# Output stage of a hybrid decoder layer: the values matmul moved behind both halves of an output block, the block's square ahead of the denominators

## What was changed

Two calls move. On TensorE the values matmul of a unit stands behind both halves of block 2u+1 instead of between them. On ScalarE the square of block 2u+1, with its Ln and Exp, stands ahead of the unit's three denominator instructions instead of behind them.

```diff
@@ scalar_program
                     score_exp(n, u, 0)
                     score_exp(n, u, 1)
                     out_square(n - 1, 2 * u)
+                    out_square(n - 1, 2 * u + 1)
                     den_inverse(n, u)
-                    out_square(n - 1, 2 * u + 1)
                     if u == 1:
                         decay_rows(n, 1)
@@ tensor_program
                     out_half(n - 1, 2 * u, 1)
                     scores(n, u, 1)
                     out_half(n - 1, 2 * u + 1, 0)
+                    out_half(n - 1, 2 * u + 1, 1)
                     values(n, u)
-                    out_half(n - 1, 2 * u + 1, 1)
                 y_out(n, 0)
```

## The program it belongs to

```python
h = rmsnorm(x, g_pre[i]);  proj = h @ w_in[i]          # (B, 2048, 1024) -> 2 * 1024
val, gate = proj[..., :MIX_W], proj[..., MIX_W:]
y_pool = pool_mixer(u_pool, ...)                       # causal window means, 384 channels
y_ssm = s5_mixer(u_ssm, ...)                           # diagonal state space, gelu, GLU, 384 channels
y_att = memory_attention(q, mem, ...)                  # 4 heads of 64, 256 memory tokens
y = jnp.concatenate([y_pool, y_ssm, y_att], axis=-1) * jax.nn.silu(gate)
out = y @ w_out[i]
x = x + rmsnorm(out, g_post[i])
```

## The kernel as it stood

| | before |
|---|---|
| time, median of 3 runs | 1088.65 us (1088.3 to 1089.18) |
| profiled execution: time, span of the slowest core | 1089.5 us, 1087.8 us |
| spans of the 8 cores | 1078.3 to 1087.8 us |
| granted TensorE clock, means of the cores | 0.955 to 0.965 |
| busy: PE, DVE, ACT, POOL | 88%, 73%, 61%, 30% |
| L1490 PE, output matmuls 128x512 | 208.8 us, x868, mean 383 ns |
| L456 ACT, square of an output block | 64.8 us, x64, mean 1013 ns |
| L818 DVE, norm of an output block | 82.1 us, x64, mean 1283 ns, 46.6 us idle before, most behind ACT L463 |

### One profiled run, no edit

How to read it: one execution, slowest core, us unless ns; L and a number is a source line. 1 busy time by engine, 2 the same in 40 slices (tenths; PEclk the granted TensorE clock), 3 DMA queues, 4 the chain that set the end, 5 groups by cost and what they waited for, 6 DMA issues and landing times.

```text
span 1087.8 us, 18176 instructions; the slowest of 8 cores (1078.3 to 1087.8 us)
## 1 busy us (share of the span) xinstructions
PE 954.0 (88%) x5954; PEld 491.6 (45%) x6056; DVE 792.4 (73%) x1006; ACT 667.5 (61%) x979; POOL 330.6 (30%) x327
## 2 busy tenths in 40 slices
PE   1576679899999899899999899898999899998996
PEld 1554334453545345443555344443545344543543
DVE  3867739739985689639975699649965799559947
ACT  3743276657656765757656675767556766667444
POOL 2670103511253014411253115411353116401450
PEclk9687789899999999999999999999999999999998
DMA  7871510317704381318604480418413570328423
GB/s 205 224 163 59 78 23 1 102 54 170 179 1 156 78 186 47 117 39 186 162 17 139 88 203 22 136 26 208 136 57 100 119 191 1 98 39 210 123 94 155
DMA packets 34907, 119.50 MB, mean 110 GB/s; under 512 B 4160, under 2 KB 5888, under 8 KB 34816
## 3 DMA queue, kind: packets, MB, share of 16 engines
q1 hardware_dynamic: 21712, 76.85, 20.8%
q0 software_dynamic: 10800, 33.10, 18.3%
q10 hardware_dynamic: 2304, 8.39, 3.0%
HBM read 88.50 MB, written 33.55 MB: 112 GB/s over the span
## 4 chain that ended last, share of the span: by engine, by line
DVE 38%; PE 34%; issue 15%; ACT 6%; DMA 4%; POOL 1%; DVEq 1%; ACTq 0%; SPq 0%; POOLq 0%
PE ps_all L1319 9%; DVE SA L845 7%; PE ps_all L1298 7%; PE ps_all L1312 5%; DVE late L845 4%; DVE late L789 4%; PE ps_all L1490 4%; DVE late L686 3%; DVE late L803 3%; PE ps_all L1511 3%; DVE late L818 3%; DVE late L804 2%; PE ps_all L1287 2%; DVE yaT L834 2%; DMA xn<-x 2%
## 5 line engine op out<-in xcount | busy, mean ns | idle before, releaser
L1319 PE MATMUL ps_all<-hT,wi 128*128 128x512 bf16 x1608 | 369.5, 381 | 17.9 <-DVE late L818 6.9
L1319 PEld LDWEIGHTS ps_all<-hT,wi 128*128 128x128 bf16 x1664 | 159.0, 98 | 201.0 <-issue 22.6
L1490 PE MATMUL ps_all<-late,Gt 128*128 128x512 bf16 x868 | 208.8, 383 | 18.3 <-DVE late L818 13.8
L1118 POOL DMA_DIRECT2D late<-x x56 | 47.9, 855 | 339.9 <-DVE late L818 337.2
L1490 PEld LDWEIGHTS ps_all<-late,Gt 128*128 128x128 bf16 x896 | 81.4, 98 | 124.5 <-issue 39.2
L732 DVE TENSOR_SCALAR hb<-xn,st_in 128x1024 bf16<-128x1024 f32 x72 | 74.3, 1036 | 65.5 <-POOL st_in L1106 63.8
L818 DVE SCALAR_TENSOR_TENSOR late<-ps_all,st_out,gpost 128x1024 f32<-128x1024 f32 x64 | 82.1, 1283 | 46.6 <-ACT st_out L463 43.4
L1298 PE MATMUL ps_all<-wi,hT 128*128 128x384 bf16 x512 | 96.3, 334 | 6.4 <-DVE Um L737 3.3
L438 ACT ACTIVATE PT<-ps_all 128x1024 bf16<-128x1024 f32 x64 | 65.4, 1022 | 52.2 <-PE ps_all L1427 52.1
L845 DVE TENSOR_TENSOR_SCAN SA<-Up 96x1040 f32<-96x1040 bf16 (+1 forms) x32 | 93.1, 2910 | 0.5
L407 ACT ACTIVATE hT<-ps_all 128x1024 bf16<-128x1024 bf16 x64 | 65.4, 1022 | 44.3 <-PE ps_all L1287 43.6
(11 more groups left out here) (150 smaller groups left out, 1503.0 us busy)
## 6 DMA issues: line engine op xcount, KB each, us to landing
xn<-x SPq DMA_DIRECT2D x67, 512.0 KB, 4.4
late<-x POOLq DMA_DIRECT2D x56, 512.0 KB, 5.8
out<-late SPq DMA_DIRECT2D x56, 512.0 KB, 3.7
Gt<-w_in ACTq DMA_DIRECT2D x16, 512.0 KB, 6.5
xn<-mem SPq DMA_DIRECT2D x8, 512.0 KB, 4.8
late<-w_out POOLq DMA_DIRECT2D x8, 256.0 KB, 10.8
hT<-x SPq DMA_DIRECT2D x4, 512.0 KB, 6.9
out<-hT SPq DMA_DIRECT2D x4, 512.0 KB, 2.6
```

The lines of the kernel that those rows point to most:

```text
L1319: ins = e.matmul(bank.v([[1, 512]], off=512 * h), lhsT=wi.v([[1, 128]], off=dc * 2048 + col), rhs=hT.v([[1, 512]], off=dc * 1024 + 512 * h ...
L1490: ins = e.matmul(bank.v([[1, 512]], off=512 * h), lhsT=Gt.v([[1, 128]], off=c * 1024 + j * 128), rhs=wo.v([[1, 512]], off=c * 1024 + 512 * ...
```

## Expected

The prediction had TensorE waiting for VectorE's fixed queue in seven output stages, each losing 2.1 us, or 1.3 under a slower clock: 9 to 15 us, taken as about 10. It forecast 1099 us, between 1093 and 1105.5, with 0.90 for slower.

## On the chip

Run time went up by 1.1%.

The changed kernel took 1101.15 us (median of 4 runs, 1100.64 to 1102.47) against 1088.91 us before: ratio 1.0111, 95% interval 1.0097 to 1.0126, so slower by 12.2 us.

The account below looks back on a forecast made before the run.

Parts of the forecast that it names:

- Nothing is removed, and VectorE's queue sets the stage: Output stages: no work goes; TensorE waits for VectorE, whose fixed queue is norm 2, scale 1, norm 3, state rotation.
- The hold of the scale: Unit 1: denominators come behind the square, ending at 742.9 us, so attention scale 1 is held about 1.3 us.
- A stage's loss: Per output stage: state input 0.8 us later, last unit's scale, norm and rotation 1.3 us later; 2.1 us together.
- As later waits may swallow some.: Over seven stages: the loss of 9 to 15 us is taken as about 10, since later waits may absorb some.
- The slower clock that hides part of the loss: Stages where a slower clock already delays unit 1's state input: the loss is only 1.3 us instead of 2.1.
- the named way to the other side: Moved waits spare TensorE's half-clock stretch after its norm 2 wait in some stages: about 1086 us; chance of faster 0.04.
- VectorE has no use for this earlier square.: Block 3's square can start at 739.2 instead of 740.15 us, but norm 3 queues behind scale 1; units 0, 2 have room.

## Looking back

### Why the prediction was right

Norm n stands here for the `out_norm` of output block n; unit u has the blocks 2u and 2u+1. A stage is the output projection of one tile, and a core has seven.

**The outcome and its main cause.** The forecast was 1099 us, slower by about 10; the time was 1101.15 us, slower by 12.2. The cause is the order on ScalarE in attention units 1 and 3: the square of the second output block (1.8 us with its Ln and Exp), and 0.96 us of waiting for that block, stand ahead of the softmax denominators that VectorE needs next. VectorE then stood idle for 1.69 us ahead of its attention scale in unit 1 and for 1.76 in unit 3, and the norm, the state input and the state rotation came after it. With the change in units 1 and 3 alone the kernel took 1100.61 us, nearly the whole loss. With the denominators put back ahead of the square in those two units and all else as changed, it took 1090.95 us: 10.2 of the 12.2 us returned. The later values matmul is the smaller part: in units 1 and 3 it cost 6.7 us (1090.95 against 1084.27 with units 0 and 2 alone changed), most of which the gain of units 0 and 2 covers in the comparison with the kernel before.

**Nothing is removed, and VectorE's queue sets the stage.** Right. VectorE's busy time is 792.4 us before and 791.8 after; its attention scale waits 44.4 us for the denominators instead of 19.9. The norm behind the scale had its input at 745.70 us and started at 749.20, because the held scale was ahead of it. The Trainium skill, page "TensorE: Matmul & The Clock Gate", section "Architectural detail", states that the queues of ScalarE and VectorE are strictly first in, first out; by that rule a ready norm can't pass a held scale, and the trace agrees, with 3.5 us between the two.

**The hold of the scale, put at 1.3 us.** Somewhat too small: counted from the stage's first state rotation, the scale of unit 1 started 21.56 us in instead of 19.98, 1.58 later. The square started 0.2 us later than I had worked out and the scale 0.3 later. VectorE's idle time, 1.69 us, is a little longer still, because the norm ahead of the scale ended 0.2 us earlier than before.

**A stage's loss, put at 0.8 us in unit 1 and 1.3 in unit 3, 2.1 together, or only 1.3 under a slower clock.** The path was right but for one link, and the size too small. At full clock the stretch from the stage's first to its second state rotation (unit 1) went from 22.85 to 24.28 us, 1.43 more, and that from the second to the third (unit 3) from 20.11 to 21.25, 1.14 more: 2.57 together. The 0.8 was the delay of the state input. In the changed kernel that matmul had ended at 749.95 us, and the rotation started at 750.48, as norm 3 ended: what was passed on was nearly the whole hold of the scale, through VectorE's queue.

**"As later waits may swallow some."** Behind the stage nothing was: from the third rotation to the next tile's first the sum is 459.7 us before and 459.1 after. Inside the stage something was. Seven stages of the medians' 1.42 + 1.13 us would be 17.9 us, but the sums of the stretches grew by 7.3 + 6.1 = 13.4. Of the 4.5 us between, 1.8 belong to the second stretches, most of it a wait for a transfer. Before, 18 of 56 second stretches were over 0.5 us longer than the median, and in 14 of these a last norm waited 0.46 to 1.43 us for a store of the output to free its buffer, as here in the kernel before:

```profile
279.30 1.28 DVE L818 SCALAR_TENSOR_TENSOR late<-ps_all,st_out,gpost 128x1024 f32<-128x1024 f32 x1 [1.00 <-DMA out<-late]
```

The other four follow a slow group of matmuls in the first stretch. After, the norms come later and wait less for stores, 0.4 us a core against 2.1, and no second stretch is that long. The forecast had taken 4.7 us off seven times 2.1 to come to about 10, without working that size out; that it is so near to the 4.5 that came back is luck. What it lacked is the loss at full clock, 2.57 us a stage instead of 2.1.

**The slower clock that hides part of the loss.** Right in kind: the other 2.6 us are in the first stretches. Before, 18 of 56 of them were over 0.5 us longer than the median (up to 24.84 us), each with eight slow matmuls behind TensorE's wait for norm 2; after, none. One such stretch of before, as windows of TensorE (length, busy, granted clock, DMA share, GB/s), beside an undisturbed one:

```profile
621.10:624.60 3.50, 3.42 (x12) 0.55 0.70 162
741.80:743.70 1.90, 1.84 (x10) 1.00 0.63 257
```

The first is the output half behind TensorE's wait for norm 2 at a granted clock of 0.55, mostly the 1.2 GHz level, and the second the same work at the 2.4 GHz level. This was also the named way to the other side, a kernel at about 1086 us by a spared slow clock. It paid back some 3 us, and the holds outweighed that. Behind a held scale a slow group hardly lengthens the first stretch: with units 1 and 3 alone changed, six such groups took 2.35 to 2.73 us instead of 1.89, and their first stretches were only some 0.1 us longer than the others of the same stage, but their second ones 0.5 to 2.3 us.

**"VectorE has no use for this earlier square."** This step failed for units 0 and 2, by a small amount. There norm 1 waited for its square by some 0.2 us behind the scan. With the change in units 0 and 2 alone the first stretch went from 22.87 to 22.67 us in the median, its long cases vanished (sum 163.3 to 159.2), and the kernel took 1084.27 us, 4.7 us less than before. In none of its 56 stages did the matmuls behind the wait for norm 2 run slow, so most of the gain is the spared clock, the way to the other side that had been named. That half of the change is a gain by itself; on top of the other half it gained nothing (1101.15 us against 1100.61 with units 1 and 3 alone changed).

### What to carry to other kernels

Where one engine serves two results to a second, in-order engine, the order that counts is that in which the second engine uses them, and it may differ between iterations of a loop: here the change, made in units 0 and 2 alone, paid (1084.27 us against 1088.98) and, made in units 1 and 3 alone, cost (1100.61 us). Before an order is changed for a whole loop, read in the timeline which input each iteration's next instruction waits for, and change only those iterations. A reordering on two engines should also be tried as a pair: TensorE's part alone took 1117.74 us, worse than both together at 1101.15. And the effects of such moves need not add up: alone, the two halves of this change gave 4.7 us less and 11.6 more, together 12.2 more.

### What was not expected of the hardware

The slower clock came and went with differences of a few tenths of a us in a wait. Counted are the stages (7 on each of 8 cores, 56 for a kernel) in which the eight matmuls behind TensorE's wait for norm 2 took longer than the 1.89 us of full clock:

| kernel | the wait for norm 2 | slow in, of 56 |
|---|---|---|
| after; units 0 and 2 alone; denominators first in units 1 and 3 | 1.65 us | 0 in each |
| units 1 and 3 alone | 1.96 us | 6 (2.35 to 2.73 us) |
| before | 1.97 us | 18 (2.29 to 3.51 us) |
| TensorE's part alone | 2.63 us | 50 |

In seven of these slow groups the granted clock was read, and it was 0.52 to 0.76. No slow group stands behind the waits of 1.65 us, some stand behind those of 1.96 and 1.97, and most of those behind 2.63 are slow. No run changed the wait and nothing else, so that its length is the cause is not shown; and why practically the same wait is followed by the slower clock in 6 stages of one kernel and 18 of another stays open.

Two rows of the kernel before show both cases behind the same wait; the first belongs to the slow window above:

```profile
621.18 3.35 PE L1490 MATMUL ps_all<-late,Gt 128*128 128x512 bf16 x8 [1.97 <-DVE late L818]
...
741.86 1.89 PE L1490 MATMUL ps_all<-late,Gt 128*128 128x512 bf16 x8 [1.97 <-DVE late L818]
```
